# Input projection split by consumer, attention placed between its pieces, softmax work in two halves and shared between two engines

### Which function is being tuned?

```python
def mixer_ab(x, w_in, sink, w_s, b_s, sgu_g, sgu_b, w_out, cos, sin):
    h = x @ w_in                                   # 256 x 1792
    q, k, v, z_u, z_v = split(h, [512, 640, 768, 1280])
    q, k = apply_rope(q, cos, sin), apply_rope(k, cos, sin)   # 8 query heads, 2 key heads of 64
    scores = q @ k.T * 64 ** -0.5                  # |distance| <= 128, else -1e30
    m = max(scores.max(-1), sink)
    p = exp(scores - m)
    a_out = (p / (p.sum(-1) + exp(sink - m))) @ v
    u = gelu(z_u)
    v = layer_norm(gelu(z_v), sgu_g, sgu_b)        # per group of 64
    b_out = u * (w_s @ v + b_s)                    # in chunks of 128 tokens
    return concat([a_out, b_out]) @ w_out          # 256 x 1024
# first layer
x = layer_norm(ALPHA * x + mixer_ab(x, ...), ln_g[0, 0], ln_b[0, 0])
x = layer_norm(ALPHA * x + (silu(x @ w_gate) * (x @ w_up)) @ w_down, ln_g[0, 1], ln_b[0, 1])
```

### What does the change do?

The projection's pieces become q, k and v (two pieces of 384 columns), then the normalised half of the gating (512), then the other half (512). PE turns and multiplies q and k between the parts of the last two pieces. The rotary embedding on DVE comes ahead of the table `p2`. The maxima and the exponentials are done in two halves of four heads; GELU reads PSUM directly; the layer-norm sums of each token tile stand before or behind the scores. DVE divides the probabilities of heads 0 to 3, ACT those of heads 4 to 7. The turned probabilities `pT` lie in the weight ring's first two slots instead of the place of the first `w1`, so the first two SwiGLU weight blocks are loaded after the product with `v`. The loads for the first `w1` are issued by SP. After the output projection PE starts the SwiGLU's first products for token tile 0 before it turns tile 1. The diff is cut: of long removed passages the first lines are shown.

```diff
@@ -18,7 +18,7 @@
 IN_W = Z0 + 512
-PROJ_N = IN_W // 4
+PIECES = ((0, 384), (384, 384), (Z0, 512), (U0, 512))
@@ -218,7 +218,8 @@
         assert r.at == w1q_at
-        pT = r(HQ, 2, SEQ)
+        scratch = r(HQ * 2 * SEQ)
+        pT = mem[:, 0:2 * ITEM].rearrange("z (h k n) -> z h k n", h=HQ, k=2)
@@ -226,7 +227,7 @@
-        start = [pT.rearrange("z a b c -> z (a b c)"), res[:].rearrange("z a b -> z (a b)")]
+        start = [scratch, res[:].rearrange("z a b -> z (a b)")]
...
@@ -281,6 +282,9 @@
+        SCORE_BANK, PT_BANK = (5, 0, 1, 4), (2, 4, 5, 0, 2, 4, 5, 3)
+        ACT_HEADS = 4
...
@@ -319,7 +326,7 @@
             for n in range(4):
-                cols = slice(n * PROJ_N, (n + 1) * PROJ_N)
+                cols = slice(PIECES[n][0], sum(PIECES[n]))
@@ -340,6 +347,11 @@
+            sp.wait_ge(s["q_out"], 16 * 4)
+            sp.wait_ge(s["p2_ok"], 1)
+            sp.dma_start(w1q[1].rearrange("z a b c -> z (a b c)"), q_of(0)).then_inc(s["q0_in"], 16)
+            sp.dma_start(w1q[0].rearrange("z a b c -> z (a b c)"), a["s5_bt"][0]).then_inc(s["bt0_in"], 16)
@@ -358,7 +370,9 @@
-            for j in range(PER):
+            load_ffn(0, 2)
+            sp.wait_ge(s["pv_ps"], 1)
+            for j in range(2):
...
@@ -494,15 +507,12 @@
-            pool.wait_ge(s["q_out"], 16 * 4)
-            pool.wait_ge(s["p2_ok"], 1)
...
+            pool.wait_ge(s["q0_in"], 16)
+            pool.wait_ge(s["bt0_in"], 16)
...
             store_w1(0, w1q[1])
+            ln_params(0)
...
@@ -753,69 +763,102 @@
             pe.wait_ge(s["xT_sb"], 4)
-            for n in range(4):
-                if n == 2:
...
+            def project(n, m, ks):
+                at, width = PIECES[n]
+                for k in ks:
+                    mm = pe.matmul(bank(4 * m + n, width), xT[:, k, m * P:(m + 1) * P],
+                                   w_in_v[:, k, at:at + width], start=k == 0, stop=k == KT - 1)
+                if k == KT - 1:
...
-            pe.wait_ge(s["proj_sb"], 8)
-            pe.wait_ge(s["rope_ok"], 2)
-            for m in range(MT):
+            def turn_qk(m):
...
+                pe.wait_ge(s["rope_ok"], m + 1)
...
                 for j in range(HKV):
-                    mm = pe.transpose(ps[:, 2, j * SEQ + m * P:j * SEQ + (m + 1) * P],
+                    mm = pe.transpose(ps[:, 4, j * SEQ + m * P:j * SEQ + (m + 1) * P],
                                       kd[:, m, j].rearrange("z a b -> z (a b)"), ident[:])
-            mm.then_inc(s["qkT_ps"], 1)
...
-            pe.wait_ge(s["qkT_sb"], 3)
-            for hd in range(HQ):
+                mm.then_inc(s["qkT_ps"], 1)
...
+            def scores(hd):
+                if hd >= 4:
+                    pe.wait_ge(s["sc_sb"], hd - 3)
...
                 for m in range(MT):
-                    mm = pe.matmul(ps[:, hd, m * SEQ:(m + 1) * SEQ], qT[o:o + HD, hd // 2, m * P:(m + 1) * P],
+                    mm = pe.matmul(ps[:, SCORE_BANK[hd % 4], m * SEQ:(m + 1) * SEQ],
+                                   qT[o:o + HD, hd // 2, m * P:(m + 1) * P],
...
-            for hd in range(HQ):
-                pe.wait_ge(s["p_ok"], hd + 1)
+            for n in range(2):
+                pe.wait_ge(s[f"win_in{n}"], 16)
+                for m in range(MT):
+                    project(n, m, range(KT))
+            pe.wait_ge(s["win_in2"], 16)
+            project(2, 0, range(KT))
+            pe.wait_ge(s["p1_ok"], 1)
+            for x in range(2):
+                for k2 in range(KT // 2):
+                    mm = pe.transpose(ps[:, 3 + 4 * x, k2 * P:(k2 + 1) * P],
+                                      p1[:, x, 2 * k2:2 * k2 + 2].rearrange("z k l d p -> z (k l d p)"),
+                                      ident[:])
+                mm.then_inc(s["p1t_ps"], 1)
+            pe.wait_ge(s["proj_sb"], 4)
+            turn_qk(0)
+            project(2, 1, range(KT // 2))
+            turn_qk(1)
+            project(2, 1, range(KT // 2, KT))
+            pe.wait_ge(s["qkT_sb"], 3)
+            for hd in range(4):
+                scores(hd)
+            pe.wait_ge(s["p1t_sb"], 2)
+            pe.wait_ge(s["win_in3"], 16)
+            project(3, 0, range(KT // 2))
+            for hd in range(4, HQ):
+                scores(hd)
+            project(3, 0, range(KT // 2, KT))
+            project(3, 1, range(KT))
...
+            def turn_p(hd):
+                pe.wait_ge(s["p_ok" if hd < ACT_HEADS else "pa_ok"], hd + 1 if hd < ACT_HEADS else hd - ACT_HEADS + 1)
...
                     for kt in range(2):
-                        mm = pe.transpose(ps[:, 2 + hd % 4, kt * SEQ + m * P:kt * SEQ + (m + 1) * P],
+                        mm = pe.transpose(ps[:, PT_BANK[hd], kt * SEQ + m * P:kt * SEQ + (m + 1) * P],
...
-            for hd in range(HQ):
+            def weigh_v(hd):
...
                                    v, pT[:, hd, kt, :], start=kt == 0, stop=kt == 1)
-            mm.then_inc(s["pv_ps"], 1)
+                if hd == HQ - 1:
+                    mm.then_inc(s["pv_ps"], 1)
...
+            pe.wait_ge(s["sc_sb"], HQ)
+            pe.wait_ge(s["gelu_ok"], 2)
+            for hd in range(4):
+                turn_p(hd)
+            for hd in range(4):
+                weigh_v(hd)
             pe.wait_ge(s["vn_ok"], 1)
-            pe.wait_ge(s["sc_sb"], 8)
...
             mm.then_inc(s["sv_ps"], 1)
+            pe.wait_ge(s["gelu_ok"], 4)
+            for hd in range(4, HQ):
+                turn_p(hd)
+            for hd in range(4, HQ):
+                weigh_v(hd)
@@ -832,21 +875,26 @@
                 mm.then_inc(s["op_ps"], 1)
-            turn_x(None, 0)
...
-            pe.wait_ge(s["x1_lo"], 4)
...
-            def ffn_gate_up(c, j):
...
+            def ffn_gate_up(c, j, tiles=range(MT)):
...
                 pe.wait_ge(s["ffn_gu_lo"], 2 * c + (j + 1))
-                for m in range(MT):
+                for m in tiles:
...
                                       (ffn_wh[:, j, w], ffn_wl[:, j, w]), kk == 0, kk == KT - 1)
-                mm.then_inc(s["ffn_used"], 1)
+                if m == MT - 1:
+                    mm.then_inc(s["ffn_used"], 1)
...
+            def first_gate_up(m):
+                pe.wait_ge(s["x1_lo"], 2 * m + 2)
+                for j in range(2):
+                    ffn_gate_up(0, j, [m])
...
+            turn_x(None, 0, first_gate_up)
@@ -886,10 +934,12 @@
             for c in range(NCH):
-                ffn_gate_up(c, 0)
+                if c:
+                    ffn_gate_up(c, 0)
...
                     s5_kernels_pe(c - 1)
-                ffn_gate_up(c, 1)
+                if c:
+                    ffn_gate_up(c, 1)
@@ -1103,8 +1153,8 @@
-            def copy_xT(turn):
-                for t in range(4):
+            def copy_xT(turn, tiles=range(4)):
+                for t in tiles:
@@ -1118,35 +1168,58 @@
-            for n in range(4):
-                if n == 2:
...
+            for n in range(2):
                 for m in range(MT):
+                    at, width = PIECES[n]
                     act.wait_ge(s["proj_ps"], MT * n + m + 1)
-                    act.copy(hsb[:, m, n * PROJ_N:(n + 1) * PROJ_N], bank(4 * m + n, PROJ_N)).then_inc(s["proj_sb"], 1)
-            act.wait_ge(s["qkT_ps"], 1)
+                    act.copy(hsb[:, m, at:at + width], bank(4 * m + n, width)).then_inc(s["proj_sb"], 1)
...
+            def gelu(n, m):
+                at, width = PIECES[n]
+                act.wait_ge(s["proj_ps"], MT * n + m + 1)
+                act.activation(hsb[:, m, at:at + width], bank(4 * m + n, width), ACT.Gelu_apprx_tanh
+                               ).then_inc(s["gelu_ok"], 1)
...
+            for x, dst in enumerate((sg, h)):
+                act.wait_ge(s["p1t_ps"], x + 1)
+                act.copy(dst[:].rearrange("z a b -> z (a b)"), bank(3 + 4 * x)).then_inc(s["p1t_sb"], 1)
+            gelu(2, 0)
+            act.wait_ge(s["qkT_ps"], 2)
...
                 act.copy(qT[:, 2 * j:2 * j + 2].rearrange("z a b -> z (a b)"), bank(j)).then_inc(s["qkT_sb"], 1)
-            act.copy(kT.rearrange("z a b -> z (a b)"), bank(2)).then_inc(s["qkT_sb"], 1)
-            act.wait_ge(s["proj_sb"], 8)
+            act.copy(kT.rearrange("z a b -> z (a b)"), bank(4)).then_inc(s["qkT_sb"], 1)
+            gelu(2, 1)
+            act.preload_act_table(ACT.Exp)
+            for part in range(2):
+                act.wait_ge(s["mx_ok"], part + 1)
+                for hd in range(4 * part, 4 * part + 4):
+                    for m in range(MT):
+                        act.activation(pr_[:, hd, m, :], pr_[:, hd, m, :], ACT.Exp,
+                                       bias=den[:, 0, 2 * hd + m:2 * hd + m + 1],
+                                       accum_out=den[:, 1, 2 * hd + m:2 * hd + m + 1]).then_inc(s["exp_ok"], 1)
+                both = slice(part * 4 * MT, (part + 1) * 4 * MT)
+                act.activation(den[:, 2, both], den[:, 2, both], ACT.Exp).then_inc(s["exp_ok"], 1)
             for m in range(MT):
```

(145 more changed lines are left out.)

18 lines of the change are left out of this document (removed).

### Where does the old version spend its time?

How to read it: one execution, slowest core, us unless ns; L and a number is a source line. 1 busy time by engine, 2 the same in 40 slices (tenths; PEclk the granted TensorE clock), 3 DMA queues, 4 the chain that set the end, 5 groups by cost and what they waited for, 6 DMA issues and landing times.

```text
span 1372.6 us, 18516 instructions
## 1 busy us (share of the span) xinstructions
PE 1224.0 (89%) x6682; PEld 979.1 (71%) x6682; DVE 1123.6 (82%) x1159; ACT 751.6 (55%) x744; POOL 140.7 (10%) x159
## 2 busy tenths in 40 slices
PE   6938698999749696799999999999999999999994
PEld 3434477778538475688888888888888888888883
DVE  8384898998565946499898898998998999988986
ACT  1151233333121534467777777777777777777772
POOL 0222720000050002510000000000000000000000
PEclk9979899999866697799999999999999999999997
DMA  9455598899886855289899899899899898998950
GB/s 327 113 209 92 173 310 310 301 338 284 244 350 260 343 218 172 96 348 380 354 365 379 333 373 380 331 374 366 361 367 366 351 378 346 363 380 341 368 226 32
DMA packets 75070, 411.90 MB, mean 300 GB/s; under 512 B 9104, under 2 KB 24208, under 8 KB 29456
## 3 DMA queue, kind: packets, MB, share of 16 engines
q1 hardware_dynamic: 67968, 376.69, 70.6%
q0 software_dynamic: 7056, 34.61, 8.9%
HBM read 386.62 MB, written 24.64 MB: 300 GB/s over the span
## 4 chain that ended last, share of the span: by engine, by line
PE 73%; DVE 16%; DMA 5%; issue 3%; ACT 2%; SPq 1%; DVEq 0%; ACTq 0%
PE ps L606 20%; PE ps L608 20%; PE ps L607 20%; DVE mem L1293 7%; PE ps L770 4%; DVE ffn_wl L1522 2%; DMA mem<-in_ffn_w 2%; PE ps L832 2%; PE ps L625 1%; DMA mem<-in_s_bt 1%; DVE res L1300 1%; DVE sg L1293 1%; DMA mem<-in_w_in 1%; PE ps L925 1%; SPq L391 1%
## 5 line engine op out<-in xcount | busy, mean ns | idle before, releaser
L696 DVE TENSOR_TENSOR wl<-mem,wh 128x2048 fp32r<-128x2048 f32 x266 | 609.6, 2294 | 77.6 <-ACT wh L665 75.6
L665 ACT CAST wh<-mem 128x2048 fp32r<-128x2048 f32 x266 | 508.8, 1913 | 135.2 <-PE ps L608 135.0
L606 PE MATMUL ps<-wh,xl 128*128 128x512 f32 x712 | 286.2, 402 | 1.4 <-DVE xl L1529 1.4
L608 PE MATMUL ps<-wh,xh 128*128 128x512 f32 x712 | 278.7, 391 | 0.0
L607 PE MATMUL ps<-wl,xh 128*128 128x512 f32 x712 | 278.1, 391 | 0.0
L608 PEld LDWEIGHTS ps<-wh,xh 128*128 128x128 f32 x712 | 134.0, 188 | 29.2
L606 PEld LDWEIGHTS ps<-wh,xl 128*128 128x128 f32 x712 | 134.1, 188 | 27.0 <-DVE xl L1529 1.6
L607 PEld LDWEIGHTS ps<-wl,xh 128*128 128x128 f32 x712 | 134.4, 189 | 25.6
L606 PE MATMUL ps<-wh,hTl 128*128 128x512 f32 x352 | 137.7, 391 | 0.0
L608 PE MATMUL ps<-wh,hTh 128*128 128x512 f32 x352 | 137.3, 390 | 0.0
L607 PE MATMUL ps<-wl,hTh 128*128 128x512 f32 x352 | 137.0, 389 | 0.0
(11 more groups left out here) (251 smaller groups left out, 1544.4 us busy)
## 6 DMA issues: line engine op xcount, KB each, us to landing
mem<-in_moe_w SPq DMA_DIRECT2D x266, 1024.0 KB, 6.7
mem<-in_ffn_w SPq DMA_DIRECT2D x33, 1024.0 KB, 8.8
w_d<-mem SPq DMA_DIRECT2D x8, 1152.0 KB, 7.6
mem<-w_d SPq DMA_DIRECT2D x8, 1152.0 KB, 8.6
mem<-q_d POOLq DMA_DIRECT2D x8, 1024.0 KB, 16.4
mem<-in_s_bt POOLq DMA_DIRECT2D x8, 1024.0 KB, 10.7
w_d<-mem POOLq DMA_DIRECT2D x8, 1024.0 KB, 9.1
mem<-w_d SPq DMA_DIRECT2D x8, 1024.0 KB, 8.9
```

The lines of the kernel that those rows point to most:

```text
L606: pe.matmul(o, ll, rh, start=start, stop=False)
L608: return pe.matmul(o, lh, rh, start=False, stop=stop)
L665: act.copy(wh[:, j, :], ring[:, slot, :]).then_inc(s["gu_hi" if j < 2 else "dn_hi"], 1)
L696: dve.tensor_tensor(wl[:, j, :], ring[:, slot, :], wh[:, j, :].bitcast(F32), ALU.subtract).then_inc(s["gu_lo" if j < 2 else "dn_lo"], 1)
```

### How long did it take before?

| | before |
|---|---|
| median of 3 runs | 1377.58 us (1374.64 to 1378.65) |
| profiled execution | 1374.55 us |
| its span in the trace | 1372.6 us |
| mean granted clock of TensorE | 0.929 |
| PE busy | 1224.0 us (89%) |
| DVE busy | 1123.6 us (82%) |
| ACT busy | 751.6 us (55%) |
| POOL busy | 140.7 us (10%) |
| DMA | 411.90 MB, mean 300 GB/s |

### What happened to the run time?

New time over old: 0.987, so faster.

The changed kernel takes 1359.06 us (median of 4 runs, 1356.44 to 1362.59) against 1377.78 us before (median of 4, 1374.64 to 1378.65). The ratio is 0.987, with a 95% interval of 0.9842 to 0.9898, so it is 18.7 us faster. The profiled executions took 1374.55 us before and 1356.44 us after, their spans are 1372.6 and 1354.6 us.

A forecast was written before the change was run, and what follows sets the result against it. The prediction saw a serial chain of small VectorE, ScalarE and TensorE steps between the projections; starting it under the input projection gave 1377.6 - 22.5 = 1355 us, range 1346 to 1365 us.

The forecast's parts named there:

- Filling the gap: Between the two projections: attention work fills VectorE's 21.79 us of idle time while TensorE still projects.
- The start of the output projection: End of the attention chain: output projection starts near 89 to 90 us instead of 112.24 us, 22 to 23 us earlier.
- The output projection itself: Projection after attention: it keeps its 29.75 us.
- The early SwiGLU products: Start of SwiGLU: early tile 0 products help TensorE but delay tile 1's turn behind about 9 us of products; no gain.
- The division on ScalarE: Attention probabilities, four heads: the division on ScalarE is hidden behind the gating layer norm.
- What reaches the end: Output projection to kernel end: transfers and GpSimd's tables also start some 20 us earlier, so nearly all of 22.5 us arrives.

### Why was the prediction right, and the step in it that failed?

**The main cause.** The change is 18.7 us faster (1377.78 to 1359.06 us, ratio 0.987, 0.9842 to 0.9898). The largest single term is that attention's work on VectorE now starts while TensorE still projects: VectorE's idle time before the first score step fell from 21.79 us to 0.56 us, and that step came 17.3 us earlier (69.42 to 52.14 us). Two more terms make up the 14.3 us by which the output projection starts earlier. From the first score step on, the chain without disturbance is 6.2 us shorter (42.82 to 36.58 us), by the rest of the reordering: exponentials in halves, division shared, part of the sums taken ahead. No run takes these apart, except that the division accounts for about 1 us. And a new collision with GpSimd costs 9.25 us (45.83 instead of 36.58 us between the two marks): -17.28 - 6.24 + 9.25 = -14.27 us.

The filled gap is not the whole gain. With the scores put back behind the projection and all else kept, the kernel took 1364.97 us and was still some 11 us faster than the kernel before, which took 1376.16 us beside it (ratio 0.9913, 0.9883 to 0.9942). Its first score step, at 64.96 us, came 4.5 us earlier than before the change, mostly because the projection itself starts earlier (11.51 us there and 11.76 us in the changed kernel, instead of 15.23 us). Two things moved it: the input had landed 2.6 us earlier (the first transposes of it at 7.29 instead of 9.92 us), and TensorE no longer waited 1.52 us for the first piece of the weights. That piece is narrower now, 384 instead of 448 columns; that the width is the reason for either is not shown. The prediction did not count these 3.5 us.

**Filling the gap: right.** The prediction said that the stages between the two projections form a serial chain in which TensorE has little to do, and that moving its first steps under the projection would shift the end. With the scores put back, VectorE idled 14.27 us again. The kernel was only 5.9 us slower, since the scores then hide part of the collision. With GpSimd's first table left out in both, the two orders took 1349.89 us (scores between the pieces) and 1362.84 us (scores behind), 13.0 us apart, with separate intervals of their ratios to the kernel before (0.9753 to 0.9851 and 0.9886 to 0.9939). So without the collision the filling is worth 13.0 us, about half of what the change then gains (1376.16 to 1349.89 us), and with it about 6 us, which the times alone do not quite set apart from nothing.

**The start of the output projection: the term that failed.** It was forecast at 89 to 90 us and came at 97.97 us. The sum took VectorE's durations between the scores and the division from rows in which GpSimd did not matter, and did not ask what GpSimd does in the new place. Its six products for the first S5 table stand at nearly the same time as before (61.5 to 76.0 us before, 63.8 to 79.2 us after). Before, they lay under VectorE's wait and its score steps, which keep 0.69 us beside them. After, they lie under steps between tensors in SBUF, most of them small, and six of these took 0.84 to 2.72 us instead of 0.17 or 0.69 us. With the six products left out the output projection started at 88.23 us and the kernel took 1349.89 us; with the same products left out of the kernel before, its ratio was 1.000 (0.998 to 1.002). So the reading of the chain was sound within 1 to 2 us, and the collision, absent from it, is what put the start 8 to 9 us late. That the reading came so close owes something to the 3.5 us by which the projection started earlier, which it did not count.

The kernel before already showed the price, in another place. Beside GpSimd's second table, VectorE's step of 128x1 elements in the residual layer norm took 2.01 us, and ended at 137.67 us with GpSimd's product that ended at 137.65 us. A step of the same form 15 us later took 0.16 us.

```profile
135.66 2.01 DVE L1293 TENSOR_TENSOR ln_s<-ln_s 128x1 f32<-128x1 f32 x1
...
135.30 2.35 POOL L486 TENSOR_TENSOR mem<-mem 128x1024 f32<-128x1024 f32 x1
```

The Trainium skill describes this under "SBUF — State Buffer", section "Who interferes with whom": VectorE and GpSimd share one pair of SBUF ports as an exclusive lock, an instruction of VectorE with two inputs in SBUF needs it beside a GpSimd instruction that reads SBUF, and the one that comes second waits for the other's whole instruction. The trace agrees: a subtraction of 128x8 elements that takes 0.17 us alone took 2.19 us and ended at 68.63 us, with GpSimd's product that ended at 68.62 us. The same section lets an instruction with at most one SBUF input pass, outside the faster modes that use both ports, and here the reductions (0.69 us) and the PSUM-reading score steps did pass. It names the scalar form (TENSOR_SCALAR) among those that can enter these modes; two such steps took 1.56 and 1.48 us here, and one that began between two of GpSimd's products, at 66.24 us, took 0.17 us. That the held ones ran in such a mode no run here shows.

**The output projection itself: right.** It was taken over at 29.75 us and measured 29.41 us. In the run with the early SwiGLU products undone it took 27.72 us, at a granted clock of 1.00.

**The early SwiGLU products: right.** The prediction counted TensorE's early start on token tile 0 and VectorE's later work on tile 1 (behind about 9 us of products, measured 7.2 us) as no gain together. With this part undone the kernel took 1358.58 us, with the same ratio of 0.987. TensorE's first product then came 14.6 instead of 8.5 us behind the output projection, VectorE's first table step 15.2 instead of 19.0 us, and the first product of gate and up 30.0 instead of 30.4 us.

**The division on ScalarE: right.** Given back to VectorE, the output projection came 1.95 us later in one run, 0.9 us of it from a changed meeting with GpSimd's products ahead of the division. So the division is worth about 1 us, a small part of the gain.

**What reaches the end: right in sign, off in size.** The prediction let "nearly all of the shift" through and added nothing. Its reason was that the transfers and GpSimd's tables start some 20 us earlier too, and the traces do not show that: GpSimd's first table came 2.3 us later (61.48 to 63.82 us), the loads for its second table 14.3 us earlier (110.60 to 96.28 us), and the first three loads of SwiGLU weights, all issued by 66.3 us before, were issued from 69.65 to 95.5 us. In fact 14.3 us at the start of the output projection became 18.0 us at the end of the span. From that start to the end the kernel before took 1260.4 us and the changed one 1256.6 us. The five runs that changed one or two things in the changed kernel took 1255.1 to 1259.1 us, and the kernel before without GpSimd's first table 1261.9 us. These are single executions that differ by up to 4 us among themselves, so the size of 3.7 us is rough. The gain lies early in the SwiGLU stage: from the first to the fifth product of gate and up on VectorE it was 81.1 us before and 79.4 us there without GpSimd's first table, 76.1 us after, and 74.8 to 76.0 us in those five. It is still there with the early products undone (75.0 us), so they are not its source. In the kernel before this stretch holds one issue of 8.84 us among the stores of the S5 table by SyncE, and one weight split (3.87 us instead of 2.27 us) beside a product of GpSimd. In the kernel before without GpSimd's first table that issue took 7.14 us, 1.7 us less, and the stretch was 1.6 us shorter. That these two explain the whole difference is only argued; no run isolates it. These 3.7 us covered part of what the collision took, so the time of 1359 us lay 4 us from the forecast 1355 us, while the shift of the output projection was 8 us short of its 22.5 us. The total is nearer than its terms were, and that is luck.

### What carries over to other kernels?

When work is moved into a gap, read not only which engine was idle there but what GpSimd does at that time: lay its rows beside VectorE's, and count each step of VectorE between SBUF tensors as if it had to wait for the end of a GpSimd product. A very small step can then cost as much as a big one (up to 2.0 us more here, on 0.17 us alone), so steps that read PSUM, and reductions, are the ones to place beside GpSimd. Moving GpSimd's products away from these steps would be the next thing to try; no run here tested it. The value of such a move is best counted from one mark to the next, here the first score step to the output projection, since it separates an earlier start from a shorter chain.

### What did the runs show of the hardware?

GpSimd is slowed too, but less: two of its products took 2.88 and 2.68 us beside VectorE instead of 2.35 us. The first of them began at 71.12 us, 0.02 us behind a VectorE step between SBUF tensors of 128x512 elements. That step kept its 0.69 us, and GpSimd's product took 0.53 us more: here VectorE was first.

The granted clock differed between executions with the same work ahead of the output projection. In the changed kernel it was 0.79 (some of the time at the level of 1.2 GHz, the rest at 2.4 GHz) in the projection's first 8 us, after a stretch at 0.76 from 80 to 90 us, which followed 11.1 us without a multiplication (11.9 us in the run named next). In the run with the early SwiGLU products undone, which does not differ up to there, it was 1.00 in the projection, after 0.87 from 80 to 89 us. The projection took 29.41 and 27.72 us. These are the two rows, first of the changed kernel, then of that run (length of the stretch, TensorE busy, weight load, VectorE, ScalarE, GpSimd, granted clock, DMA share, GB/s):

```profile
98.00:106.00 8.00, 8.00 (x15) 3.48 (x16) 2.29 (x1) 1.97 (x2) 0.10 (x1) 0.79 1.06 288
```

```profile
97.30:105.00 7.70, 7.70 (x18) 3.43 (x19) 2.29 (x1) 1.92 (x2) 0.07 (x1) 1.00 1.06 292
```

So 1.7 us of difference between two such kernels can be the clock alone.
